# A decoder layer on eight cores: where the attention steps carry their filler work, and when the conditioning blocks load

## The edit

It touches four things. In `start_order()` the tiles and half products are placed ahead of the conditioning blocks by one place, and in `load` the six blocks of `AFTER_X` wait until a given tile of x has landed. The early blocks of v = 2 begin one GLU product later, and block (2, 6) comes right behind the value projection. The half-projections of q 1, 2 and 3 are set at other steps of the attention, and so are the conditioning blocks; one of these, `MIDDLE[10]`, moves behind branch product 1. `ring_order()` lists the loads in the new order; the load of the cached values now stands ahead of `MIDDLE[7]`. Some small items (statistics, its root, the convolution's normalization, the copies of the samples' q) move by some steps.

```diff
--- before.py
+++ after.py
@@ -30,11 +30,11 @@
 
 def start_order():
 
-    out = [("ada", 0, 0), ("T", 0), ("T", 1), ("ada", 1, 0), ("T", 2), ("T", 3), ("ada", 0, 1), ("T", 4), ("T", 5), ("ada", 1, 1), ("T", 6), ("T", 7),
+    out = [("ada", 0, 0), ("T", 0), ("T", 1), ("ada", 1, 0), ("T", 2), ("T", 3), ("T", 4), ("ada", 0, 1), ("T", 5), ("T", 6), ("ada", 1, 1), ("T", 7),
            ("ada", 0, 2), ("T", 8), ("ada", 1, 2), ("T", 9), ("ada", 0, 3), ("ada", 1, 3)]
-    out += [("H", "k", 0), ("H", "k", 1), ("ada", 0, 4), ("H", "k", 2), ("H", "q", 0), ("ada", 1, 4), ("H", "q", 1), ("H", "q", 2), ("ada", 0, 5)]
-    out += [("H", "v", t) for t in range(5)] + [("ada", 1, 5)] + [("H", "v", t) for t in range(5, 10)] + [("H", "g", 0), ("ada", 0, 6)]
-    out += [("H", "g", 1), ("H", "g", 2), ("G", 4), ("ada", 1, 6), ("G", 6), ("ada", 0, 7), ("G", 7), ("ada", 1, 7), ("G", 8)]
+    out += [("H", "k", 0), ("H", "k", 1), ("H", "k", 2), ("ada", 0, 4), ("H", "q", 0), ("H", "q", 1), ("ada", 1, 4), ("H", "q", 2)]
+    out += [("H", "v", t) for t in range(5)] + [("ada", 0, 5)] + [("H", "v", t) for t in range(5, 10)] + [("H", "g", 0), ("ada", 1, 5)]
+    out += [("H", "g", 1), ("H", "g", 2), ("G", 4), ("ada", 0, 6), ("G", 6), ("ada", 1, 6), ("ada", 0, 7), ("G", 7), ("ada", 1, 7), ("G", 8)]
     return out
 
 
@@ -61,10 +61,11 @@
 CONV_AT = {("glu", i, c): ((4 * i - 8, 4 * i - 7, 4 * i - 6)[c],) if c < 2 else (4 * i - 6, 4 * i - 5) for i in range(2, 8) for c in range(3)}
 LASTV = [("conv", 24), ("v", 0), ("v", 1), ("v", 2), ("conv", 25), ("v", 3), ("v", 4), ("conv", 26), ("v", 5), ("v", 6), ("conv", 27), ("v", 7), ("v", 8), ("v", 9)]
 LASTV += [("conv", g) for g in range(28, NG)]
-EARLY = {("glu", i): (2, i - 2) for i in range(2, 8)}
-EARLY[("v",)] = (2, 6)
+AFTER_X = {("ada", 0, 1): 1, ("ada", 1, 1): 3, ("ada", 0, 2): 5, ("ada", 1, 2): 6, ("ada", 0, 3): 7, ("ada", 1, 3): 8}
+EARLY = {("glu", i): (2, i - 3) for i in range(3, 8)}
+EARLY[("v",)] = (2, 5)
 MIDDLE = [("ada", v, b) for b in range(6) for v in (3, 4)][0:11]
-BEHIND = {3: ("ada", 4, 5), 5: ("ada", 3, 6), 7: ("ada", 4, 6), 9: ("ada", 3, 7), 11: ("ada", 4, 7)}
+BEHIND = {1: MIDDLE[10], 3: ("ada", 4, 5), 5: ("ada", 3, 6), 7: ("ada", 4, 6), 9: ("ada", 3, 7), 11: ("ada", 4, 7)}
 
 
 PRE = [("proj", "q", 1, 0, 0), ("proj", "q", 1, 0, 1)]
@@ -74,27 +75,23 @@
 
     steps = [[] for n in range(NU + 2)]
     for k in range(4):
-        steps[k].append(("proj", "q", 1, 1 + k // 2, k % 2))
+        steps[2 * k].append(("proj", "q", 1, 1 + k // 2, k % 2))
     for i in (1, 2):
         for k in range(6):
-            steps[8 * i + k].append(("proj", "q", i + 1, k // 2, k % 2))
-    for i, at in enumerate(((5, 6, 7), (10, 14, 15), (18, 22, 23))):
-        for k in range(3):
-            steps[at[k]].append(MIDDLE[3 * i + k])
+            steps[8 * i + (0, 1, 3, 4, 6, 7)[k]].append(("proj", "q", i + 1, k // 2, k % 2))
+    for at, item in [(1, ("ada", 2, 7))] + list(zip((3, 10, 13, 18, 21, 27, 29, 32, 33, 34), MIDDLE)):
+        steps[at].append(item)
     for k in range(6):
         steps[25 + k].append(("proj", "gate", 0, k % 3, k // 3))
         steps[31 + k].append(("proj", "gate", 1, k % 3, k // 3))
-    steps[28].append(MIDDLE[9])
-    steps[33].append(MIDDLE[10])
     for q in range(4):
         steps[7 + 8 * q].append(("row", 2, q))
-    steps[4].append(("stat",))
-    steps[2].append(("ada", 2, 7))
+    steps[5].append(("stat",))
     return steps
 
 
 PIECES = pieces()
-CNORM = {n: k for k, n in enumerate([15, 22, 23] + list(range(24, 37)))}
+CNORM = {n: k for k, n in enumerate([14, 19, 22] + list(range(24, 37)))}
 
 
 def gate_order():
@@ -132,9 +129,7 @@
         out.append(key)
         if key in EARLY:
             out.append(("ada", *EARLY[key]))
-    for i in range(3):
-        out += [("q", i + 1)] + ([("ada", 2, 7)] if i == 0 else []) + MIDDLE[3 * i:3 * i + 3]
-    out += [("gate", 0), MIDDLE[9], ("gate", 1), MIDDLE[10]]
+    out += [("ada", 2, 6), ("q", 1), ("ada", 2, 7), MIDDLE[0], ("q", 2), *MIDDLE[1:3], ("q", 3), *MIDDLE[3:5], ("gate", 0), *MIDDLE[5:7], ("gate", 1), *MIDDLE[7:10]]
     for kind, j, *b in gate_order():
         if kind == "gate":
             out.append(("gate", j))
@@ -427,6 +422,8 @@
 
             def load(*key):
                 n = SLOT[key]
+                if key in AFTER_X:
+                    pool.wait_ge(xs_in[AFTER_X[key] % 3], AFTER_X[key])
                 if n >= NRING:
                     pool.wait_ge(pe_done, ("ring", n - NRING))
                     pool.wait_ge(ring_in[n % NRING], n - NRING)
@@ -462,7 +459,7 @@
                     pool.wait_ge(pe_done, ("gate", 15))
                     for k in (4, 5):
                         wo_in[k].up(e.dma_start(out=woR[k][:], in_=wo[k]), "all")
-                if key == ("gate", 2):
+                if key == MIDDLE[7]:
                     pool.wait_ge(pe_done, ("S", 31))
                     cache_in.up(e.dma_start(out=vcb[:], in_=vcd.rearrange("p (s g c) -> p s g c", g=4, c=65)), "all")
                 load(*key)
@@ -476,7 +473,7 @@
                     wt_in.up(e.dma_start(out=ids[:], in_=idsd), "all")
                 if key == ("glu", 2):
                     state_in[0].up(e.dma_start(out=XP[:, 0:16, 0:128], in_=stTd[:, 0:16, :]), "all")
-                if key == ("glu", 3):
+                if key == ("glu", 5):
                     pool.wait_ge(dve_done, ("gf", 1))
                     state_in[1].up(e.dma_start(out=XP[:, 16:32, 0:128], in_=stTd[:, 16:32, :]), "all")
                 if key == ("v",):
@@ -824,6 +821,7 @@
                     group(ps[take(u)][:, 0:256], [(uT[:, 8 + kc, x * 128:(x + 1) * 128], r[:, kc, :]) for kc in range(8)], u)
             release("v")
             early("v")
+            ada_cols(2, 6, ALL)
 
             def scores(n):
 
@@ -1559,6 +1557,7 @@
                                      in_=qT[:, :, 1024:1152].rearrange("p (i a) (t s) -> p a i t s", a=2, s=16)[:, ab, :, :, :]), "qs")
 
             early("v")
+            ada_cols(2, 6)
             biggest(0)
             biggest(1)
             for n in range(NU + 2):
@@ -1568,13 +1567,13 @@
                     norm(n - 1)
                 if n + 2 < NU:
                     biggest(n + 2)
-                if n == 14:
+                if n == 11:
                     dve.wait_ge(act_done, "croot")
                     dve.go(e.reciprocal(out=cr[:], in_=cr[:]))
                 if n in CNORM:
                     cnorm(CNORM[n])
-                if n in (23, 24):
-                    sample_q(n - 23)
+                if n in (25, 26):
+                    sample_q(n - 25)
                 if 1 <= n <= NU and ATT[n - 1][0] == "s":
                     turned_o(n - 1)
```

## The program it belongs to

```python
mod = silu(c) @ w_ada + b_ada                       # 6 vectors of 2048 per sequence: sh1 sc1 g1 sh2 sc2 g2
u = layer_norm(x) * (1 + sc1) + sh1
q, k, v, glu_a, glu_b, gate_a, gate_b = split(u @ w_in)
attn = windowed attention(rope(q), rope(k), v)       # 16 heads, 4 kv heads, window 128, learned sinks
conv = silu(layer_norm(depthwise_conv31(glu_a * sigmoid(glu_b))))
merged = sigmoid(gate_a) * (attn @ w_br_attn) + sigmoid(gate_b) * (conv @ w_br_conv)
x = layer_norm(ALPHA * x + g1 * (merged @ w_out))
h = silu(u2 @ w_ffn_gate) * (u2 @ w_ffn_up)          # u2 from x with sh2, sc2
y = layer_norm(ALPHA * x + g2 * (h @ w_ffn_down))
```

## Where the time went without the edit

| what | value |
| --- | --- |
| time, median of 3 runs | 2085.07 us (2082.54 to 2404.27) |
| the profiled execution's own time | 2083.23 us |
| its span, slowest core | 2081.6 us (cores: 2069.5 to 2081.6) |
| TensorE busy | 1956.4 us, 94% |
| VectorE busy | 797.3 us, 38% |
| ScalarE busy | 444.6 us, 21% |
| chain that ended last | TensorE 84%, VectorE 7%, DMA 5% |

### One profiled run, no edit

One profiled execution on the slowest core, in us unless ns is written; L12 is line 12 of the kernel. 1 busy time (PEld: TensorE's weight loads), 2 busy tenths in 40 slices (PEclk: granted clock), 3 DMA queues, 4 the chain that ended last, 5 costly groups with the idle time before them and its releaser, 6 DMA issues.

```text
span 2081.6 us, 33621 instructions; the slowest of 8 cores (2069.5 to 2081.6 us)
## 1 busy us (share of the span) xinstructions
PE 1956.4 (94%) x13845; PEld 1167.5 (56%) x13892; DVE 797.3 (38%) x1467; ACT 444.6 (21%) x823; POOL 99.4 (5%) x185
## 2 busy tenths in 40 slices
PE   1298999999999999999999999999999999999997
PEld 1255667776566666644566665445666544566543
DVE  3427557778321222368811111331111134211188
ACT  2421223666611111126620000000000000000022
POOL 0001010000000000000000000000000000000000
PEclk9999999999999999999999999999999999999998
DMA  9999667657654845773457875234573324443522
GB/s 209 214 171 174 123 121 156 110 94 137 125 128 82 141 83 94 131 221 131 142 113 156 192 174 110 44 79 81 103 143 62 64 58 81 85 78 62 101 112 111
DMA packets 52214, 249.50 MB, mean 120 GB/s; under 512 B 10584, under 2 KB 20440, under 8 KB 25088
## 3 DMA queue, kind: packets, MB, share of 16 engines
q0 software_dynamic: 29104, 171.58, 46.3%
q1 hardware_dynamic: 22960, 75.77, 11.3%
HBM read 392.60 MB, written 30.88 MB: 203 GB/s over the span
## 4 chain that ended last, share of the span: by engine, by line
PE 84%; DVE 7%; DMA 5%; issue 2%; ACT 2%; SPq 0%; DVEq 0%; ACTq 0%
PE quad L665 62%; PE quad L999 5%; PE quad L766 4%; PE quad L911 4%; DMA xs<-xin 3%; PE quad L778 1%; PE quad L675 1%; DVE tW L1607 1%; DMA gluD<-glS 1%; PE quad L840 1%; DVE XR L1729 1%; DMA XP<-gluD 1%; DVE tmp L1720 1%; PE quad L717 1%; PE quad L867 1%
## 5 line engine op out<-in xcount | busy, mean ns | idle before, releaser
L665 PE MATMUL quad<-mergedT,ring 128*128 128x384 bf16 x4224 | 688.9, 326 | 1.5 <-ACT tA L1273 0.9
L665 PEld LDWEIGHTS quad<-mergedT,ring 128*128 128x128 bf16 x4224 | 412.4, 98 | 274.7 <-issue 2.8
L665 PE MATMUL quad<-ring,hT 128*128 128x512 bf16 x1128 | 247.4, 379 | 1.3
L665 PE MATMUL quad<-uT,ring 128*128 128x384 bf16 (+2 forms) x1488 | 245.0, 327 | 0.9 <-ACT sgt L1150 0.9
L665 PEld LDWEIGHTS quad<-uT,ring 128*128 128x128 bf16 x1488 | 145.5, 98 | 98.4 <-issue 1.3
L665 PEld LDWEIGHTS quad<-ring,hT 128*128 128x128 bf16 x1152 | 112.7, 98 | 135.7
L1686 DVE TENSOR_TENSOR hT<-quad,tA 128x384 bf16<-128x384 f32 x66 | 36.8, 558 | 300.9 <-PE quad L665 294.2
L1686 DVE TENSOR_TENSOR hT<-quad,tB 128x384 bf16<-128x384 f32 x66 | 36.8, 558 | 300.3 <-PE quad L665 300.3
L1273 ACT ACTIVATE tA<-quad 128x384 f32<-128x384 f32 x66 | 32.5, 492 | 552.6 <-PE quad L665 552.6
L766 PE MATMUL quad<-uT,ring 128*128 128x384 bf16 (+1 forms) x576 | 100.8, 334 | 0.0
L1273 ACT ACTIVATE tB<-quad 128x384 f32<-128x384 f32 x66 | 32.5, 492 | 304.7 <-PE quad L665 304.7
(11 more groups left out here) (235 smaller groups left out, 2005.7 us busy)
## 6 DMA issues: line engine op xcount, KB each, us to landing
ring<-w POOLq DMA_DIRECT2D x71, 1024.0 KB, 8.3
ring<-wa POOLq DMA_DIRECT2D x48, 1024.0 KB, 17.6
ring<-wgt POOLq DMA_DIRECT2D x16, 1024.0 KB, 11.7
xs<-xin SPq DMA_DIRECT2D x10, 1024.0 KB, 21.5
XS<-xin SPq DMA_DIRECT2D x9, 1024.0 KB, 4.9
x1D<-XS SPq DMA_DIRECT2D x9, 1024.0 KB, 3.9
XR<-x1D SPq DMA_DIRECT2D x9, 1024.0 KB, 5.7
ring<-wbr POOLq DMA_DIRECT2D x8, 1024.0 KB, 7.8
```

The source lines that it names most:

```text
L665: ins = e.matmul(out, lhsT=lhsT, rhs=rhs, start=(i == 0), stop=(i == len(pairs) - 1))
```

## On the chip

The edit cost 1.2% of the run time.

| | before | after |
| --- | --- | --- |
| time, median | 2083.88 us | 2108.8 us |
| ratio after to before | | 1.0117, 95% interval 1.0094 to 1.0140 |
| span of the slowest core | 2081.6 us | 2104.2 us |
| TensorE busy | 1956.4 us | 1967.6 us |
| granted clock, mean of the dies | 0.995, 0.997 | 0.989, 0.988 |

The kernel got 1.2% slower, some 24 us.

What follows compares the result with a forecast made beforehand. TensorE was taken to bound the kernel nearly everywhere except at its start, where it waits for tiles and a block while DMA engines are full. 2083 - 15 - 3 + 9 = 2074 us, 8 times in 10 between 2060 and 2089.

Steps and rivals of the forecast that it cites:

- The start, minus 15 us: At the kernel's start, tiles loaded first let the half products begin near 105 us: 15 us gained.
- the blocks land in time: At the start, behind the first half products: conditioning blocks arrive in time, leaving only TensorE's own work.
- The 120 us: At the start of the kernel before: TensorE is busy without holes only from about 120 us.
- The sum of 86 us: Transfers at the start: ten tiles and the eight blocks ahead of the half products take 86 us.
- The attention, minus 3 us: In the attention, more even filler between dependent parts shortens small waits, Ob's 4.9 us the largest: 3 us off.
- Gate 2's bare load, plus 9 us: After the attention, gate 2 waits for gate 1's buffer; its load, 8.3 us to landing, costs 9 us with issue.
- The rival named: Start and gate 2: late conditioning blocks stall TensorE as tiles did, gate 2's shared load takes 18 us; 2095 us.

## Review

### Why the prediction was wrong

Forecast were 2074 us and a range up to 2089 us; measured 2108.8 us, 1.2% above before. The main cause, 12 of some 23 us: the loads of gates 2, 3 and 4, which the new order holds back until the last attention step releases gate 1's buffer. TensorE waits for gate 2, and the stretch between the attention and the first branch product grows from 48.2 to 60.1 us. The rest is 4 us in the attention itself and 6 us ahead of it. With the new start taken out the kernel is still 1.0111 times as long as before; with the new start alone it is as fast as before (2082.64 and 2085.49 us). With two conditioning blocks moved out of the way, so that gates 2 and 3 load in time, it takes 2099.74 us, and with the GLU stage's order put back as well 2094.44 us.

- **The start, minus 15 us: this step failed.** The prediction had the half products begin near 105 us instead of 120 and "the blocks land in time". The 120 us were misread: before, they begin at 108 us. After, they begin at 98 us, so the gate on x tiles did what it should. Then TensorE waited, 7.0 us at the most, for a conditioning block that landed at 128 us; before, TensorE came to that block at 130 us and found it there. The clock fell to 0.50, 1.2 GHz, in that wait. With the new start alone, 2 us were left of the gain when the first GLU result went out to DRAM, its store took 2 to 3 us longer, and the first convolution product begins at 202 us in both. The share of the DMA engines is 0.87 to 1.10 in every 25 us up to 200 us in both kernels. So the new order only moved the wait, from the tiles to a block and to the trip over DRAM. The sum of 86 us counted the tiles and the blocks ahead of the half products, and stopped there. The Trainium skill, "TensorE: Matmul & The Clock Gate", section "HAM oscillation — how this bites in real kernels", warns that a wait for a transfer puts the clock back and makes the next products start slow; the trace agrees (0.50 at 125 to 130 us, 0.62 at 560 to 570 us). What it costs here is small: behind the 8.4 to 11.3 us of waiting for gate 2 it is 1.6 to 2.7 us, and with TensorE kept busy through that wait the clock stayed at 1.00 and the stage got 1 us shorter.
- **The attention, minus 3 us: failed.** The wait for `Ob` (the attention's output block), 4.9 us before, is 4.6 us after. The attention takes 4 us more (188.2 for 184.2 us) though it holds one conditioning block fewer, 11 for 12; TensorE's idle time in it grew from 8.8 to 12.2 us. With two further blocks taken out it takes 184.1 us, as long as before with three blocks less. So the new order of the attention steps costs some 3 to 5 us; which of the moved pieces does it was not tried.
- **Gate 2's bare load, plus 9 us: right in kind, 3 us short, and only half of the story.** The load lands 7.8 to 10.7 us after its issue and TensorE waits 8.4 to 11.3 us for it; with the clock's fall behind it the stage grew by 12 us. Unseen was the trip of the convolution over DRAM that starts some 6 us later. Its first eight stores take 8 to 10 us beside two ring loads, and 16 to 28 us in the kernels where four start. With gate 2 alone loaded early, TensorE did not win the 12 us: the wait turned into one of 2.2 to 11.3 us for the turned convolution, and the branch stage grew from 300 to 310 us. The Trainium skill, "DMA: Bandwidth & Descriptors", section "Queues, rings and completion order", says that each DMA engine takes turns between the queues that have work for it; the trace agrees in that the stores do go on while the ring loads run, 2 to 3 times slower.
- **Not priced at all: the stretch from the start to the attention, 6 us, of which the GLU stage's new order is 4 to 5 us.** The early blocks and the convolution's state were placed otherwise there; the prediction passed over it. The first convolution product starts at 206 to 208 us in every kernel with the new placement, and at 202 or 203 us in the three without. The first GLU result's way back from DRAM took 20.9 to 22.0 us instead of 16.5 to 17.2; with the old placement put back it took 14.9 to 17.2 us. Why that load is slower stays open.
- **The rival named,** conditioning blocks that make TensorE wait and a gate 2 load of 18 us beside the three behind it, with 2095 us, had the right places but not the prices: the waits for blocks behind the first half product were 2.9 to 7.0 us, and gate 2's load took at most 10.7 us. It too left out the attention and the GLU stage.

The terms as measured, by the medians of eight cores: first half product 10 us early, first convolution product 4 us late, first attention product 6 us late, last one 10 us late, first branch product 22 us late, last one 23 us late. Against the forecast that is 32 of the 35 us: 15 us for the start that gave nothing, 7 us in the attention (4 more instead of 3 less), 3 us at gate 2, 6 us ahead of the attention and 1 us in the branch stage. (These are medians of the cores; the time is that of the slowest.)

### What to carry to other kernels

In a ring of n buffers, count for each load which one stands n places ahead and when that is released: whatever is used right after a block held long (here gate 1, in use for six steps) must not be its n-th follower. Where DMA engines are full up to some point, follow the sum up to that point, and not to the first product that gets its data sooner. And when a wait is to be removed, look at what else starts near that moment: the transfers behind it will meet it.

### What the runs showed that was not expected

Eight stores of the convolution, each of a 32-partition slice, took 8 to 10 us to issue beside two 1 MB loads of the other queue, 10.8 to 23.0 us beside three, and 16 to 28 us beside four; among the cores of one kernel the later ones had the longer times. The waits of 8.4 to 11.3 us with the clock down to 0.50 in them cost little more than their own length, 1.6 to 2.7 us: filling them with products kept the clock at 1.00 and won 1 us.
